# Eight late sources given other places, and the two halves of Xf ahead of the third quarter's masks, in an eight-core RWKV and attention layer

## The edit

It adds and removes no computation. It gives these steps other places in the engines' lists:

- ACT, unit 0: the load of the sigmoids' table, from after level 3's copies to after level 4's.
- DVE and POOL: `probs_summed(2)` and `weights(2)`, from the head of unit 1 to the end of unit 0.
- DVE, turns 1 to 8: `fixed(0)`, `fixed(1)`, `within(2)`, `within(3)` where it was `fixed(0)`, `within(2)`, `fixed(1)`, `within(3)`.
- DVE: `lora_split(2)` and `lora_split(3)`, from ahead of level 0 in units 2 and 4 to the end of level 3 in units 1 and 3.
- DVE, unit 0: `scores(1)` from the end of level 0 into level 1, behind the mask of level 2's first group; `rk_product(0)` from level 0 to level 1; `keep(0)` from level 1 to level 2. PE, unit 0: `bonus_sum(0)` from level 1 to level 2.
- DVE, units 3 and 5: `kk_unit` from the end of level 0 to that of level 1, where it is in units 0 and 1 already; units 2, 4 and 6 keep it at level 0.
- PE, unit 0: `s_qk(0)` ahead of `turn(0, 2)`.

More of the change, by code:

```diff
@@ L590, in _ @@
                     if it == 0:
-                        if lev == 3:
+                        if lev == 4:
                             act.preload_act_table_set(SIGMOIDS)
@@ L952, in _ @@
                     squares_low(it + 1)
-                if it == 1:
-                    probs_summed(2)
                 if begin:
@@ L965, in _ @@
                     fixed(0)
+                    fixed(1)
                 if begin:
                     within(2)
-                if end:
-                    fixed(1)
                 if begin:
@@ L994, in _ @@
                     k_scaled(it + 1)
-                if it and not par and it + 2 < NU:
-                    lora_split(j + 1)
                 if it == 1:
@@ L1008, in _ @@
                         joint(lev + 1, 0)
-                    if it == 0 and lev == 3:
-                        scores(2)
+                    if it == 0 and lev in (1, 3):
+                        scores((lev + 1) // 2)
                     chain_s(pi, lev)
@@ L1014, in _ @@
                     xr_evac(it, lev + 1, 1)
-                    if it == 0 and lev == 0:
+                    if it == 0 and lev == 1:
                         rk_product(j)
-                        scores(1)
-                    if nxt and lev == (0 if it > 1 else 1):
+                    if nxt and lev == (1 if it == 0 or par else 0):
                         kk_unit(it + 1)
+                    if par and lev == 3 and it + 3 < NU:
+                        lora_split(j + 2)
                     if it == 0 and lev and lev % 2 == 0:
                         probs_summed(lev // 2 - 1)
+                        if lev == 4:
+                            probs_summed(2)
                     if lev == 1 and not nxt:
@@ L1025, in _ @@
                         rk_product(j)
-                    if lev == 1 and par == 0:
+                    if lev == (1 if it else 2) and par == 0:
                         keep(j)
@@ L1159, in _ @@
                     pool.tensor_tensor(Tr[par][:, G4[g], :], Tr[par][:, G4[g], :].bitcast(F32), bc(ident, 4), ALU.add).then_inc(sem("t0"), 1)
-                if it == 1:
-                    weights(2)
                 for g in range(2):
@@ L1183, in _ @@
                     weights(1)
+                    weights(2)
             for f in range(NF):
@@ L1550, in rows_of_pair @@
                         gate_mm(j)
-                    elif lev == 1:
+                    elif lev == (1 if it else 2):
                         pe.wait_ge(sem("gate"), j + 1)
@@ L1637, in _ @@
                 for g in range(2):
-                    turn(it, 2 + g)
                     if it == 0 and g == 0:
                         s_qk(0)
+                    turn(it, 2 + g)
                     first_blocks(g)
```

## The computation

```
h = modulate(rms_norm(x), sh1, sc1);  proj = h @ w_in0
q, k, v = attention columns;          p = the rest, mixed with the token before (shift_mu)
# attention: 8 heads, 2 key heads, window of two 64-token chunks, a sink per head
m = max(max(s), sink);  pe = exp(s - m);  probs = pe / (sum(pe) + exp(sink - m));  o = probs @ v
# RWKV-7, 8 heads of 64
decay = exp(-exp(-softplus(-(w0 + tanh(w_lo) @ w_up)) - 0.5));  a = sigmoid(a0 + a_lo @ a_up)
g = sigmoid(g_lo) @ g_up;  kk = unit(k * k_k);  k = k * (1 + (a - 1) * k_a)
state = state * decay + (state @ -kk) (kk * a)^T + v k^T;   y = state @ r      (token by token)
y = norm(y) * lnx_g + lnx_b + sum(r * k * r_k) * v          # the last term is the bonus
x = x + g1 * (concat(y * g, o) @ w_out)
x = x + g2 * ((silu(conv(h2 @ up_gate)) * conv(h2 @ up)) @ w_down),  h2 = modulate(rms_norm(x), sh2, sc2)
```

## Where the time went without the edit

| | us |
|---|---|
| median of 3 runs | 609.3 (607.22 to 611.13) |
| the profiled execution | 609.54 |
| its span on the slowest core (core 3) | 607.7 |
| spans of the eight cores | 601.6 to 607.7 |
| PE busy, core 3 | 559.7 (92%) |
| DVE, ACT, POOL busy | 436.4 (72%), 325.5 (54%), 224.6 (37%) |

### Its profile

One profiled execution on the slowest core, in us unless ns is written; L12 is line 12 of the kernel. 1 busy time (PEld: TensorE's weight loads), 2 busy tenths in 40 slices (PEclk: granted clock), 3 DMA queues, 4 the chain that ended last, 5 costly groups with the idle time before them and its releaser, 6 DMA issues. The chain is left out here.

```text
span 607.7 us, 10440 instructions; the slowest of 8 cores (601.6 to 607.7 us)
## 1 busy us (share of the span) xinstructions
PE 559.7 (92%) x3903; PEld 500.4 (82%) x3903; DVE 436.4 (72%) x844; ACT 325.5 (54%) x606; POOL 224.6 (37%) x166
## 2 busy tenths in 40 slices
PE   0799999999998899989988999999998899999996
PEld 0598888887987788888887888898987789999995
DVE  2997787893447767797788887786453246888886
ACT  4564442121647667679766777684752174444442
POOL 0300331123352645462646536284300025444442
PEclk9999999999998589989999899999999999999999
DMA  8998397955310002000200002000205089999910
GB/s 259 341 337 260 93 305 229 302 213 207 124 51 1 9 3 70 1 2 10 70 1 2 1 1 70 2 2 1 106 1 207 2 286 333 346 336 343 355 82 35
DMA packets 16545, 82.01 MB, mean 135 GB/s; under 512 B 1648, under 2 KB 2416, under 8 KB 13680
## 3 DMA queue, kind: packets, MB, share of 16 engines
q1 hardware_dynamic: 16496, 81.34, 39.8%
HBM read 80.81 MB, written 0.52 MB: 134 GB/s over the span
## 5 line engine op out<-in xcount | busy, mean ns | idle before, releaser
L1187 POOL TENSOR_TENSOR dlo<-slot,dhi 128x1024 fp32r<-128x1024 f32 x22 | 52.2, 2371 | 113.8 <-ACT dhi L635 113.8
L487 ACT ACTIVATE XR<-ps 128x512 fp32r<-128x512 f32 x144 | 78.4, 593 | 17.7 <-PE ps L1193 16.5
L1193 PEld LDWEIGHTS ps<-h,slot 128*128 128x128 f32 x704 | 82.0, 190 | 3.6 <-issue 1.7
L1193 PE MATMUL ps<-h,slot 128*128 128x130 f32 x704 | 82.5, 275 | 1.5 <-DVE h L1055 1.5
L682 DVE SCALAR_TENSOR_TENSOR junk<-adat,cond 128x1024 f32<-128x1024 f32 x40 | 63.4, 1584 | 11.0 <-DMA adat<-adaw 8.7
L885 DVE SCALAR_TENSOR_TENSOR sh<-sh,pend,ps 64x64 f32<-64x64 f32 x128 | 35.7, 279 | 35.0 <-PE ps L1193 32.1
L1099 POOL TENSOR_TENSOR wlo<-wraw,whi 128x1024 fp32r<-128x1024 f32 x9 | 23.5, 2616 | 93.2 <-ACT whi L351 93.2
L1193 PE MATMUL ps<-XR,Pm 128*128 128x256 f32 (+1 forms) x320 | 57.3, 304 | 0.1
L1157 POOL TENSOR_TENSOR Tr<-Lm,con 128x512 fp32r<-128x512 f32 x16 | 20.4, 1275 | 76.9 <-DVE Km L933 76.9
L1193 PE MATMUL ps<-Pm,XR 128*128 128x128 f32 x256 | 42.9, 292 | 5.1 <-DVE Pm L923 5.1
L923 DVE TENSOR_TENSOR Pm<-ps,con 128x256 fp32r<-128x256 f32 x80 | 33.5, 422 | 17.8 <-PE ps L1193 16.7
(11 more groups left out here) (244 smaller groups left out, 1332.1 us busy)
## 6 DMA issues: line engine op xcount, KB each, us to landing
slot<-wffn SPq DMA_DIRECT2D x22, 1536.0 KB, 25.1
adat<-adaw SPq DMA_DIRECT2D x40, 512.0 KB, 6.9
wring<-wown SPq DMA_DIRECT2D x5, 1024.0 KB, 6.4
wraw<-wpre SPq DMA_DIRECT2D x9, 512.0 KB, 7.4
X<-xF SPq DMA_DIRECT2D x4, 1024.0 KB, 11.5
adas<-adaw SPq DMA_DIRECT2D x8, 512.0 KB, 13.1
wo<-wout SPq DMA_DIRECT2D x4, 1024.0 KB, 5.1
con<-consts SPq DMA_DIRECT2D x1, 736.0 KB, 10.1
```

Of the source, the lines that this page charges most:

```text
L487: act.activation(XR[:, 4 * g + 2 * b:4 * g + 2 * b + 2, :, :].rearrange("p a b c -> p (a b c)"), ps[:, 2 * g + b, :], ACT.Copy).then_inc(s ...
L1187: pool.tensor_tensor(dlo[:, f % 4, :], slots[f % RING][:, 2 * D:], dhi[:, f % 4, :].bitcast(F32), ALU.subtract).then_inc(sem("dlo"), 1)
L1193: return pe.matmul(dst, lhsT, rhs, start=start, stop=stop, skip_group_check=True)
```

## Timing with the edit

Faster: a run takes 2.6% less time than it did.

The changed kernel took 593.3 us, the median of five runs, against 607.8 us for the kernel before beside it. The ratio is 0.974 (95% interval 0.971 to 0.978). The profiled execution took 593.1 us with a span of 591.3 us on core 3; the eight cores' spans are 585.8 to 591.3 us. So the forecast of 595.5 us was 2.2 us too high. The 14.0 us gained by its sum stand against 16.4 us in the profiled executions and 14.5 between the medians; the sum had started from 609.5 us, 1.7 above this median of the kernel before. The sum is made of terms by unit, and these say more than the total.

What follows compares the result with a forecast made beforehand. PE was taken as the path in units 1 and later, broken by short waits mostly ended by DVE, with falls of the clock. Terms 3.4 + 1.4 + 0.75 + 6.6 - 1.6 + 2.8 + 0.6 = 13.95 us gave 609.54 - 14.0 = 595.5 us, range 590.5 to 602.5.

Steps and rivals of the forecast that it cites:

- `lora_split`: Units 2 and 4: PE's 1.66 us wait and the 1.7 us clock loss behind it go, 3.3 us each, 6.6 in all.
- Its price at the new place: End of level 3, units 1 and 3: the split delays DVE's state step by 0.8 us each, 1.6 in all.
- `kk_unit` and `Xf`: `kk_unit`: 1.4 us each in units 3 and 5; `Xf`: 0.2 each in units 3, 5 and 7, none in even units.
- `weights(2)`: Unit 1: moving it ends PE's wait of 0.94 us; POOL's copy for `first_blocks` is late next, so 0.75 us gained.
- The start: Unit 1, `miss(0)` to `am_mm(0)`: 5.1 us in place of 6.5, at the higher clock, so 1.4 us gained (0 to 2.9).
- The table load: Unit 0, ACT: behind the copies the 1.28 us load leaves the path to the next unit's `miss(0)`, 1.3 us gained.
- Rival 4: Table load in unit 0: a drain hidden behind ACT's next copy gives 1.1 us more, 594.4 us; chance 0.05.
- unit 0's sum: Unit 0: `s_qk(0)` 1.1 us, new order of levels 1.0 and table load 1.3, together 3.4 us gained.
- the levels: Unit 0: reordered masks, maxima, bonus product and `keep` mainly shorten the product by 1.1 us; 1.0 us gained (0.3 to 2.0).
- Rival 1: New waits or falls despite shorter waits keep the clock low in units 0, 1, 2, 4: 599 to 601.5 us; chance 0.20.
- Rival 2: A wait behind unit 0's `keep` spreads the low clock past unit 1, 67 us low: 621 us; chance 0.03.
- Rival 3: Everywhere another DVE step or POOL's chain is late next, two thirds of the gain lost: 605 us; chance 0.12.

Runs made afterwards that it cites:

- Experiment 1: Changed kernel with both `lora_split` put back ahead of level 0 in units 2 and 4: 618.07 us, against 625.95 for the kernel before.
- experiment 7: Changed kernel with each `lora_split` ahead of `within(0)` in units 2 and 4: 609.8 us, ratio 0.974 to the kernel before.
- experiment 10: Changed kernel with `weights(2)` and its sums, the apart halves of `Xf`, and `kk_unit` from unit 3 on put back: 596.85 us.
- experiment 3: Changed kernel with unit 0's table load put back behind level 3's copies: 614.83 us, against 625.95 for the kernel before.
- experiment 5: Kernel before with only unit 0's maxima, bonus product, bonus sum and `keep` at their new levels: 609.86 us, against 610.9 to 614.1 for the kernel before.
- experiment 2: Changed kernel with unit 0's maxima, bonus product, bonus sum and `keep` at their old levels: 612.64 us, against 625.95 for the kernel before.
- experiment 8: Kernel of experiment 7 with POOL's copy for each group right behind that group's two steps: 613.0 us, ratio 0.978 to the kernel before.
- experiment 11: Kernel of experiment 7 with unit 0's `scores(2)` behind level 4's second-group mask, its exponentials at level 4: 590.2 to 593.9 us, ratio 0.966 to the kernel before.
- experiment 12: Kernel of experiment 11 with PE's `lora(3, 1)` behind `miss(1)` in unit 1: 587.2 and 589.3 us, ratio 0.960 to the kernel before.
- experiment 4: Changed kernel with `s_qk(0)` put back behind unit 0's third transposes: 614.18 us, against 625.95 for the kernel before.

## Review

### Why the prediction was right, and where a term was off

By unit on core 3, from the sum's terms and from the windows:

| | forecast | measured | difference |
|---|---|---|---|
| unit 0 | -3.4 | -6.5 | -3.1 |
| unit 1: start, weights, split (-1.4 - 0.75 + 0.8) | -1.35 | -1.5 | -0.15 |
| units 2 and 4 (3.3 each) | -6.6 | -7.0 | -0.4 |
| unit 3 (kk, `Xf`, split) | -0.8 | -0.9 | -0.1 |
| unit 5 (kk, `Xf`) | -1.6 | -1.8 | -0.2 |
| unit 7 (`Xf`) | -0.2 | -0.2 | 0 |
| first stage | 0 | +1.4 | +1.4 |

That the total came within 2.2 us is in part luck: on core 3 unit 0 gave 3.1 us more than forecast, and the first stage, in which nothing was changed, took 1.4 of them back. Two of the prediction's own signs of being wrong also came: a low clock in unit 1, and waits of over 1 us at new places (2.10 and 1.11).

- **`lora_split`: the wait right, the fall right on most cores.** Experiment 1 brings back the wait of 1.67 us alone (1.8 us a unit) or with the fall (3.4). The forecast counted both, which fits core 3, where the fall was in both units; but with the split back alone the fall came in six cases of sixteen, so that this half of the term isn't the split's alone. Its price at the new place was forecast from bounds of 0.3 and 2.5 us; PE's wait grew from 0.29 to 1.11 us, 0.8, and experiment 7 gives 0.8. It is made as the value taken was: POOL's product ends at 237.96 and the first cast at 238.04, 0.24 us late, and the first subtraction loses 0.36 to POOL's copy. So 0.6 of the 1.7 us that the four take are company. The Trainium skill (SBUF — State Buffer, SBUF: two separate sides) says that a POOL instruction and a DVE instruction in a two-port mode, or with two inputs in SBUF, exclude each other on a shared pair of ports for a whole instruction. The trace agrees, also in what it leaves alone: the mask and the reduction of 200.70 and 201.04, which read PSUM, take their usual 0.41 and 0.68 us beside `khb`.
- **`kk_unit` and `Xf`, right, with `kk_unit` worth less in unit 3.** The operation takes 0.69 us in units 3 and 5, and experiment 10 gives 1.5 us in unit 5 and 0.9 in unit 3 for its place, where 1.4 each was forecast, and 0.23 for `Xf` in odd units. In even units the wait for POOL grew from 0.21 to 0.50 us, which takes the gain back, as forecast.
- **Unit 1, right as a sum.** `weights(2)` is worth 1.5 us, twice the forecast's 0.75: with it put back PE is 1.13 us behind at the wait and 1.45 by `first_blocks`, as POOL's copy there, which the forecast named as late next, was later too. The start gave less: PE reaches `am_mm(0)` 5.59 us after `miss(0)` (6.54 before), 0.95 us sooner where 1.4 was forecast, for the clock did fall there (3.4 us at 206.4 on core 3, 1.5 to 6.5 us over the cores).
- **The table load, right.** Its wait of 1.36 us became 0.44, and it is worth 1.1 us by experiment 3. Rival 4, the drain, is out: the load starts at 206.29 and the next instruction at 207.58, 1.29 us later. The Trainium skill (ScalarE: Activation LUTs, What ACT_TABLE_LOAD costs) has 1.38 us more for a drain; the trace doesn't agree, before or after.
- **The step that missed is unit 0's sum: 3.4 us forecast, 6.5 measured.** The forecast priced waits, the bonus product, and the lower clock only in passing ("some of the work behind it, which ran at the lower clock", in the 1.1 us for `s_qk(0)`, and likewise in the 1.0 for the levels). On core 3 PE's idle time fell by 1.25 us only, and in the medians by 2.2 (5.2 to 3.0). The rest is clock: core 3 had 14.6 us low in unit 0 before and none after, and its busy time fell by 5.25 us, 0.36 for each, the price that experiment 5 gives too. The forecast had priced the clock for units 2 and 4, from unit 2, and didn't carry that to the unit with the longest low stretches.
- **And within it, the levels.** On core 3 DVE did save 2.4 us (1.46 + 1.22 + 1.37 became 0.34 + 0.93 + 0.34 us, the middle one being L785), more than the 1.1 that the forecast saw; but experiment 2 gives back only `keep`'s part of it, the bonus product staying short. And PE idled no less: the forecast has "PE will wait about as long as it did at level 3", and that wait was 0.45 us on core 3 (1.5 on five others); in its place came 2.10, as the maxima met POOL's `khb`. All that the levels gave, 2.8 us alone and 1.3 as the last of the edits, is clock.

The wait of the kernel before at level 3:

```profile
202.76 1.12 PE L1193 MATMUL ps<-Pm,XR 128*128 128x128 f32 x4 [0.45 <-DVE Pm L923]
```

Rival 1 came about in part: the new wait of 2.10 us in unit 0 has a fall behind it on core 3, in unit 1. It cost less than its 2.5 us since the falls of unit 0 itself were gone, which it had not thought of. Rival 2, the same wait spreading the low clock to the end of unit 1, had its place right and its price not: 3.4 us low and not 67. Rival 3 is shown in small in the wait that grew behind POOL and in experiment 8, not in the sum.

What stays open is why the clock came back in unit 0. Long waits don't sort the cases: the levels alone have waits of 0.87, 2.1 and 0.96 us, where the kernel before has 0.87, 1.37 and 1.36 on core 3, and less than half of its low time, and two cores with the same waits differ by 7 us of it. No run here varied the work ahead of a fall by itself.

### What to carry to other kernels

Split the length of each stage into the bound engine's idle and busy time before you price an edit: where the busy time holds a low clock, an edit can be worth more than the wait that it removes (here 3.4 us for a wait of 1.67, and in unit 0 2.8 us with no idle time saved), and this belongs in the sum of every stage that has one. An odd job ahead of an awaited instruction should be placed by what the other elementwise engine does at that moment, not only by how long it takes: a tiny operation put beside a long one of POOL can be a long operation. A wait that is left can also be handed on: the edit of experiment 11 gave its whole 2.5 us only with that of experiment 12 behind it.

### What the runs showed of the hardware

Some DVE operations in the company of a long one of POOL lasted until it ended or half a microsecond more, however small they were: 1.35 us for 128 by 4 elements (0.16 with POOL idle), 2.75 for the product `km` (0.98), 1.78 for `t` (0.69), 1.37 for the last step of `keep` (0.34). Two that read PSUM were not held: beside `khb` a mask took 0.41 us and a reduction 0.68, as elsewhere. The clock fell behind waits of 0.87 to 2.45 us, yet not behind each: the wait of 0.87 us of experiment 4 had a fall on two cores of eight, that of 1.67 us of experiment 1 on four, that of 2.45 us of experiment 11 on five, and the one of 1.50 us in unit 3 on none. A low microsecond cost 0.49 us in unit 2 and 0.36 in unit 0; one at the granted clock of 0.81 some 0.2 in unit 0, an estimate from experiment 1.
